# A weight slab's split moved from three to four slabs ahead of its use, in a ring of five, with the splits regrouped at the stage borders

## What was changed

`LEAD` goes from 3 to 4, so that the split of slab n, which earlier had its place beside slab n - 3, now has it beside slab n - 4. The slot of slab n is that of slab n - 5. One more split stands in the first norm (`split_hi(3)`, `split_lo(3)`). In ScalarE's `enter` the squares of tile 0 come ahead of the split. In VectorE's sequence the split that stood inside a border (between `products` of tile 0 and the scale) goes away for mlp0, qkv, mlp1, ffn0 and ffn3, stays one for ffn2 and conv, and becomes two for pool; two splits instead of one stand after `norm_split` of tile 1, except for pool and ffn1. In the last step of a feed-forward stage, the one split ahead of `gated_mid` now stands behind it, and the one behind `transposed` is gone.

```diff
-LEAD = 3
+LEAD = RING - 1
...
@@ ScalarE, enter
+                for n in norms:
+                    squares(n, 0)
                 for g in before:
                     ahead(g)
-                for n in norms:
-                    squares(n, 0)
...
@@ ScalarE, start
                 norm_out("gate_in", t, lambda k: vec("mix", k))
                 split_hi(1 + t)
+            split_hi(3)
...
@@ VectorE, start
                 norm_split("gate_in", t)
                 split_lo(1 + t)
+            split_lo(3)
...
@@ VectorE
-            enter("mlp0", residual(last("mlp0"), 0), [last("mlp0") - 1], [last("mlp0")])
+            enter("mlp0", residual(last("mlp0"), 0), (), [last("mlp0") - 1, last("mlp0")])
-            enter("qkv", residual(last("qkv"), 1), [last("qkv") - 1], [last("qkv")])
+            enter("qkv", residual(last("qkv"), 1), (), [last("qkv") - 1, last("qkv")])
-            enter("mlp1", residual(last("mlp1"), 2), [last("mlp1") - 1], [last("mlp1")])
+            enter("mlp1", residual(last("mlp1"), 2), (), [last("mlp1") - 1, last("mlp1")])
...
@@ VectorE, ffn, step
                     at_end = c == FFN_CHUNKS - 1
-                    ahead(g)
+                    if not at_end:
+                        ahead(g)
                     if unit0 is not None and c >= 2:
                         ada(unit0 + c - 2, 0)
                     for t in range(TT):
                         gated_mid(c, t)
-                    if at_end:
-                        transposed(c, 2)
-                        ahead(g + 1)
-                        return
-                    ahead(g + 1)
+                    ahead(g if at_end else g + 1)
                     if c == 1:
                         for m in MODS.get(name, ())[1:]:
                             modulation(name, m)
+                    if at_end:
+                        transposed(c, 2)
+                        return
                     transposed(c)
...
-            enter("ffn0", residual(last("ffn0"), 3), [last("ffn0") - 1], [last("ffn0")], block_norm)
+            enter("ffn0", residual(last("ffn0"), 3), (), [last("ffn0") - 1, last("ffn0")], block_norm)
-            enter("pool", residual(last("pool"), 4, 0.5, 0), [last("pool") - 1])
+            enter("pool", residual(last("pool"), 4, 0.5, 0), [last("pool") - 2, last("pool") - 1])
-            enter("ffn2", residual(last("ffn2"), 6, 0.5, 2), [last("ffn2") - 1], [last("ffn2")])
+            enter("ffn2", residual(last("ffn2"), 6, 0.5, 2), [last("ffn2") - 2], [last("ffn2") - 1, last("ffn2")])
-            enter("conv_in", residual(last("conv_in"), 7, 0.5, 3), [last("conv_in") - 1], [last("conv_in")])
+            enter("conv_in", residual(last("conv_in"), 7, 0.5, 3), [last("conv_in") - 2], [last("conv_in") - 1, last("conv_in")])
-            enter("ffn3", residual(last("ffn3"), 8, 1.0, 4), [last("ffn3") - 1], [last("ffn3")])
+            enter("ffn3", residual(last("ffn3"), 8, 1.0, 4), (), [last("ffn3") - 1, last("ffn3")])
```

## The program it belongs to

```python
for i in range(DEPTH):
    mod = (cond @ ada_w[i] + ada_b[i]).reshape(B, N_SUB, N_MOD, D_MODEL)
    shift, scale, gate = mod[:, :, 0], mod[:, :, 1], mod[:, :, 2]

    h = modulate(rms_norm(x, norm_g[i, 0]), shift[:, 0], scale[:, 0])
    x = x + 0.5 * gate[:, 0, None, :] * swiglu(h, ffn_w_in[i, 0], ffn_w_out[i, 0])

    h = modulate(rms_norm(x, norm_g[i, 1]), shift[:, 1], scale[:, 1])
    ...                       # y = pool_mixer(h, ...) in layer 0, conv_mixer(h, ...) in layer 1
    x = x + gate[:, 1, None, :] * y

    h = modulate(rms_norm(x, norm_g[i, 2]), shift[:, 2], scale[:, 2])
    x = x + 0.5 * gate[:, 2, None, :] * swiglu(h, ffn_w_in[i, 1], ffn_w_out[i, 1])
return rms_norm(x, final_g)
```

## The kernel as it stood

| | |
|---|---|
| time, median of 3 | 1589.44 us |
| the profiled execution's own time, its span | 1590.01 us, 1588.3 us |
| PE busy | 1520.4 us (96%) |
| DVE busy | 1047.5 us (66%) |
| ACT busy | 704.3 us (44%) |
| mean granted TensorE clock | 0.985 |
| DMA mean rate | 218 GB/s |

### Its profile

How to read it: one execution, slowest core, us unless ns; L and a number is a source line. 1 busy time by engine, 2 the same in 40 slices (tenths; PEclk the granted TensorE clock), 3 DMA queues, 4 the chain that set the end, 5 groups by cost and what they waited for, 6 DMA issues and landing times.

```text
span 1588.3 us, 17438 instructions
## 1 busy us (share of the span) xinstructions
PE 1520.4 (96%) x7069; PEld 1248.8 (79%) x7069; DVE 1047.5 (66%) x1220; ACT 704.3 (44%) x879; POOL 39.0 (2%) x63
## 2 busy tenths in 40 slices
PE   6899999999899999899998899998999999999998
PEld 4788888888787888778887688886788878778886
DVE  5658776645449667677886778886644564764554
ACT  5355444633445454534443533435334453453442
POOL 1000000000000000100000000000000000000000
PEclk9999999999899999999999999999999999999999
DMA  7448777547317787668996279895455545455552
GB/s 260 158 166 311 291 265 265 186 159 268 115 69 288 268 291 296 214 212 291 318 318 211 80 256 321 303 316 194 159 186 185 186 159 186 142 176 186 186 187 91
DMA packets 202203, 346.19 MB, mean 218 GB/s; under 512 B 9563, under 2 KB 105059, under 8 KB 202124
## 3 DMA queue, kind: packets, MB, share of 16 engines
q1 hardware_dynamic: 161708, 267.22, 48.8%
q10 hardware_dynamic: 40416, 77.86, 13.7%
HBM read 343.96 MB, written 1.09 MB: 217 GB/s over the span
## 4 chain that ended last, share of the span: by engine, by line
PE 84%; DVE 7%; ACT 4%; DMA 2%; POOL 1%; issue 1%; SPq 0%; DVEq 0%; POOLq 0%; ACTq 0%
PE up_ps L1282 50%; PE acc L1282 29%; PE tr_ps L1374 3%; DVE w_lo L830 2%; ACT w_hi L498 1%; DMA ada_raw<-in_ada_w 1%; DVE ada_acc L903 1%; PE tr_ps L1282 1%; POOL msq L470 1%; DVE res L942 1%; ACT xn L518 1%; DVE xn L939 1%; PE tr_ps L1556 1%; ACT xn L533 1%; PE tr_ps L1463 1%
## 5 line engine op out<-in xcount | busy, mean ns | idle before, releaser
L830 DVE TENSOR_TENSOR w_lo<-raw,w_hi 128x2048 fp32r<-128x2048 f32 x245 | 555.2, 2288 | 178.9 <-ACT w_hi L498 178.7
L1282 PE MATMUL up_ps<-w_hi,xT_hi 128*128 128x512 f32 x1264 | 503.8, 399 | 8.1 <-DVE xT_lo L860 7.0
L1282 PE MATMUL up_ps<-w_hi,xT_lo 128*128 128x512 f32 x1264 | 495.7, 392 | 0.0
L1282 PE MATMUL up_ps<-w_lo,xT_hi 128*128 128x512 f32 x1264 | 495.2, 392 | 0.0
L498 ACT ACTIVATE w_hi<-raw 128x2048 fp32r<-128x2048 f32 x245 | 460.1, 1915 | 31.0 <-DMA raw<-in_conv_w_in 11.3
L1282 PEld LDWEIGHTS up_ps<-w_hi,xT_hi 128*128 128x128 f32 x1264 | 239.3, 189 | 61.6 <-DVE w_lo L830 6.6
L1282 PEld LDWEIGHTS up_ps<-w_hi,xT_lo 128*128 128x128 f32 x1264 | 239.0, 189 | 51.2
L1282 PEld LDWEIGHTS up_ps<-w_lo,xT_hi 128*128 128x128 f32 x1264 | 239.4, 189 | 47.1
L1282 PE MATMUL acc<-w_hi,hT_hi 128*128 128x512 f32 x624 | 199.4, 393 | 0.5 <-DVE hT_lo L840 0.5
L903 DVE SCALAR_TENSOR_TENSOR ada_acc<-ada_raw,cond,ada_acc 128x512 f32<-128x512 f32 x252 | 189.2, 751 | 16.1 <-DMA ada_raw<-in_ada_w 8.4
L1282 PE MATMUL acc<-w_lo,hT_hi 128*128 128x512 f32 x624 | 197.6, 390 | 0.0
(11 more groups left out here) (123 smaller groups left out, 857.5 us busy)
## 6 DMA issues: line engine op xcount, KB each, us to landing
raw<-in_ffn_w_in SPq DMA_DIRECT2D x176, 512.0 KB, 4.8
ada_raw<-in_ada_w ACTq DMA_DIRECT2D x72, 1024.0 KB, 7.8
raw<-in_ffn_w_out SPq DMA_DIRECT2D x88, 512.0 KB, 4.4
raw<-in_w_up SPq DMA_DIRECT2D x64, 512.0 KB, 5.4
raw<-in_w_down SPq DMA_DIRECT2D x64, 512.0 KB, 4.3
raw<-in_b_w_qkv SPq DMA_DIRECT2D x36, 512.0 KB, 4.3
raw<-in_conv_w_in SPq DMA_DIRECT2D x24, 512.0 KB, 4.3
raw<-in_a_w_in SPq DMA_DIRECT2D x16, 512.0 KB, 7.5
```

The costliest lines, as they stand in the source:

```text
L830: nc.vector.tensor_tensor(w_lo[:, slot, :], raw[:, slot, :], w_hi[:, slot, :].bitcast(F32), ALU.subtract).then_inc(lo_ready, 1)
L1282: return nc.tensor.matmul(dst, a, b, start=start, stop=stop, skip_group_check=True)
```

## On the chip

The edit cost 0.59% of the run time.

The changed kernel took 1597.26 us (median of 5 runs, 1595.93 to 1601.77) against 1589.3 us for the kernel before (5 runs, 1588.45 to 1590.01): a ratio of 1.0059 (95% interval 1.0041 to 1.0079), so 0.6% slower. The profiled execution took 1596.60 us, with a span of 1594.8 us against 1588.3 us.

The account below looks back on a forecast made before the run. The prediction took TensorE as the limit inside stages, held back by VectorE's late norm only at borders. Gains of 13 us against losses of 5.4 us were put at net 7.5 us: 1582.0 us, range 1577.0 to 1588.0.

Parts of the forecast that it names:

- Steady steps should stay as they are: Inside stages: a split waits 4.8 us for its reload, then 1.8 and 2.3 us of splitting, about 9 of 16.8 us; no cost.
- The sum of losses: Start, about 1.8 us for ScalarE's extra split, plus 1.2 us each at ffn0, ffn2 and ffn3: together 5.4 us.
- The way to the other side: Modulation weights on the same DMA engines delay reloads, copies and gated products: half a microsecond in some 50 chunks, 1607 us; slower 0.10.
- The extra split ahead of the first gelu: At the start ScalarE has one more split, about 1.8 us, ahead of a gelu TensorE already waits 0.6 us for.
- Two remainders ahead of the first gated product: After the second norm tile VectorE has two splits instead of one (2.29 us); counted 1.2 us each at ffn0, ffn2, ffn3.
- The gains at the borders: Stage entries: about 5 us each for ffn2 and conv, 2 for pool, 1 for mlp0, qkv and mlp1 together: 13 us.
- ffn2's entry: Split out of the residual's way gains 3.7 us, shorter pause some 1.5 us of clock: about 5; loss there 1.2 us.
- conv's: Entry of conv: about 5 us gained, from the split taken out of the way and the clock kept up.
- Pool's entry: Entry of pool: 2 us gained, as two splits now stand ahead of the scale.
- The entries of mlp0, qkv and mlp1: Entries of these three stages: 1 us gained together.

## Looking back

### Why the prediction was wrong

The prediction was 1582.0 us, faster by 7.5 us; the kernel was slower by 8.

**Main cause.** With the lead of four, splits of weight slabs stand on ScalarE and VectorE in front of work that TensorE needs at once, and some of them wait for a slab that has only just been asked for. Between mlp1's seventh chunk and ffn0's second this cost 5.5 us: ScalarE stood 5.64 us before the first slab of ffn0 (landed 10.17 us after its issue), TensorE waited 3.7 us for `hT_lo`, the remainder half of the transposed tile, and the 48 matmuls behind took 12.70 us, where 48 in steady chunks take 10.88 to 10.93. With the copies of that tile put ahead of the split the stretch fell by 3.7 us; with the two loads for the pool moved out of that slab's way instead, by 4.2 us. In mlp1's second chunk TensorE waited for VectorE's reduction of the modulation: 2.5 us instead of 1.5, with 0.9 us for `hT_lo` ahead of it and 48 matmuls in 12.08 us instead of 10.93 behind. The stretch of mlp1's first two chunks grew by 3.8 us; with the reduction alone put ahead of the remainder in front of it, it was at 38.64 us, against 38.95 before. With the queued splits at the start and at the entries of ffn0, ffn2 and ffn3 spread again, the kernel took 1592.53 us, 4.7 us less. With all these places mended and the lead left at four the kernel took 1581.49 us, 0.9954 of the kernel before (0.9939 to 0.9969). So it is the order of the work around the splits, with the late slab, and not the lead by itself, that made the change slower.

**The step that failed: "Steady steps should stay as they are", taken as the whole cost of the later reload.** The sum of losses has the start and three entries, 5.4 us, and nothing for the splits inside the mlp stages that stand ahead of the copies and the modulation. The runs showed 5.5 us from mlp1's seventh chunk to ffn0's second, where the sum has 1.2 us, and 3.8 us in mlp1's first two chunks, where it has nothing: 8.1 us more than the sum allows. Between the sum's 7.6 us of gain and the 6.5 us by which the changed kernel's profile is longer lie 14.1 us; the other 6 are mostly gains ahead of mlp1, at ffn1 and at conv that did not come. In chunks that are truly steady the step held: four chunks of mlp1 (90.68 and 90.66 us) and some nine of ffn2 (145.87 and 145.83 us) took the same time, although ScalarE's waits for the feed-forward input slabs rose from 3.9 us in one to 132.3 us in 44. The first line is of the kernel before, the second of the changed one:

```profile
ACT w_hi L498 <- DMA raw<-in_ffn_w_in: 3.9, 1, 3.9
```

```profile
ACT w_hi L498 <- DMA raw<-in_ffn_w_in: 132.3, 44, 7.2
```

But the prediction took the median landing of 4.8 us for every slab and laid only the steady step beside it. It did not go through the last two chunks ahead of a stage or the second chunk of mlp1, where the copies and the modulation stand close behind a split, and it did not ask what else the queue carries there: the slab that mattered took 10.17 us. The median of a group of DMAs says nothing of the one that follows a burst.

**The way to the other side that the prediction gave** (late reloads, copies and gated products behind them) was the right mechanism and the wrong size: half a microsecond in each of 50 chunks and 1607 us. It struck at single places: 3.7 us of waiting ahead of ffn0, 3.4 us in mlp1's second chunk (1.5 us before), 0.7 us at mlp0's end, 0.9 and 0.6 us in ffn1's second and third chunks.

**The losses at the borders.** The extra split ahead of the first gelu: 1.8 us predicted, 1.7 us in the profile; the wait for the gelu rose from 0.6 to 2.4 us. Two remainders ahead of the first gated product: 1.2 us at three entries, and the profile has three waits for it, the longest 1.2, 3.6 us in all. These waits were sized right. At ffn3 the wait of 1.2 us took the place of one of 1.0 us for scaled tokens, and the stretch from conv's last input chunk to the end did not get longer (235.77 and 235.60 us).

**The gains at the borders.** ffn2's entry: 3.8 us net predicted, 3.4 us measured. conv's: 5 us predicted, 3.2 us measured. With the kernel before kept up to the middle of ffn1 and the lead of four from there on, both gains were there again (3.4 and 3.3 us) and the kernel took 1582.73 us, 0.9958 of the kernel before. The split that the residual had waited for left the path, and TensorE's wait for scaled tokens went from 3.9 and 4.0 us to 1.0 and 1.0 us. The granted clock in these stretches rose from 0.96 and 0.98 to 1.00, as forecast, but TensorE's busy time fell by 1.3 us at ffn2 and 0.7 us at conv, not 1.5 us each. Stretches of the changed kernel (us, then busy us of PE, PE's weight loads, DVE, ACT and POOL with the number of instructions, clock, DMA share, GB/s) and then of the kernel before:

```profile
1074.75:1113.56 38.81, 36.13 (x165) 28.43 (x164) 31.71 (x49) 21.96 (x38) 3.19 (x4) 1.00 0.76 250
1274.41:1359.20 84.79, 82.42 (x373) 66.26 (x373) 50.86 (x59) 42.25 (x57) 3.19 (x4) 1.00 0.55 184
```

```profile
1061.44:1103.60 42.16, 37.43 (x164) 29.75 (x164) 31.88 (x49) 21.82 (x38) 3.19 (x4) 0.96 0.68 223
1264.51:1352.53 88.02, 83.13 (x373) 67.63 (x373) 50.78 (x59) 41.91 (x57) 3.19 (x4) 0.98 0.54 177
```

Pool's entry was put at 2 us, and at the entry itself most of it came: from the transposes ahead of ffn0's last down product to ffn1's products behind the transposes of the second token tile TensorE took 47.69 us (862.52 to 910.21) instead of 49.26 (849.60 to 898.86). Then the stretches with ffn1's second and third chunks lost 1.1 us (910.21 to 933.59, and 898.86 to 921.13) and 0.9 us (to 957.15, and to 943.81), the chain of waits there running through slabs that landed 4.88 and 9.50 us after their issue:

```profile
914.97 4.88 DMA raw<-in_ffn_w_in
939.47 9.50 DMA raw<-in_ffn_w_in
```

The whole stretch from ffn0's second chunk to ffn1's next to last is so 0.5 us longer. The entries of mlp0, qkv and mlp1 were put at 1 us together; the stretches up to mlp1 are 1.8 us longer. That says nothing either way: with the lead of four only from ffn1 on, where the instructions up to there are those of the kernel before, the same stretches took 442.49 us instead of 438.95.

**What stays open.** The shares of the edits do not add up closely. From the stretches, the copies put first explain some 4 to 5 us; the median fell by 6.3 us. Medians of one kernel differ by about a microsecond from one set of runs to the next (the kernel before: 1589.3, 1589.38 and 1590.18 us), and all 12 runs on record of the changed kernel spread from 1594.7 to 1602.66 us, so this was not settled. The edits of order were not tried with the lead of three: the reduction put first, for one, could also have shortened the 1.5 us that the kernel before waits for it. How much of the 0.5% the lead gives and how much the order would give alone is not shown; what is shown for the longer lead, with its borders, is the gain at ffn2 and conv.

### What to carry to other kernels

A longer lead on an engine that runs one fixed sequence is only free where nothing urgent stands behind the prefetching step: for each such step, ask when its input lands there (behind which other transfers in the queue, not by the median) and what the next instruction on the same engine releases. Raise the lead and put the urgent small work, the copies, the reductions and the first gated product, ahead of the long optional one; here the same lead took 0.6% more time than the kernel before in one order and 0.5% less in the other. A steady stretch that stays equal says nothing of the last chunk of a stage and the first ones of the next.

### What the runs showed of the hardware

The landing time of equal 512 KB loads on one queue spread from 4.3 to 10.2 us between 637 and 660 us of the changed kernel, the latest behind 1.8 MB of other loads. With 1.25 MB of these issued later, ScalarE waited 2.23 us for the slab instead of 5.64. After an idle stretch of 3.74 us the granted clock was down: the first pair of matmuls took 1.22 us and the next two 1.05 us each, and from 660.98 us on a pair took 0.62 us again; over 644 to 664 us the granted clock was 0.91 on average, a mix of 1.2 and 2.4 GHz. Idle stretches of 0.89 and 2.49 us some 5 us apart, in mlp1's second chunk, were followed by slow pairs too (1.05 us), and one of 1.46 us in the kernel before was not: the 48 matmuls behind it took 10.93 us. The page "TensorE: Matmul & The Clock Gate" of the Trainium skill, section "What's actually happening", has two states for TensorE's clock, 1.2 GHz when idle and 2.4 GHz when busy; the trace agrees in that pairs start 0.85 us apart first and 0.46 us apart later, near half speed and full speed. The stretch from the gate mixer's second chunk to mlp0's first took 73.52 us in the kernel before (32.54 to 106.06) and 76.92 us (33.16 to 110.08) in the kernel with the lead of four only from ffn1 on, whose instructions there are the same: a difference of 3 us between two profiles is no evidence in that stage. mlp1's first two chunks, in contrast, took 38.95 and 38.96 us in the same two profiles.
